# Hybrid decoder block on 8 cores: attention outputs of four remainders gathered in the score banks, and the division moved to GpSimd

**Profile.** One profiled execution on the slowest core, in us unless ns is written; L12 is line 12 of the kernel. 1 busy time (PEld: TensorE's weight loads), 2 busy tenths in 40 slices (PEclk: granted clock), 3 DMA queues, 4 the chain that ended last, 5 costly groups with the idle time before them and its releaser, 6 DMA issues.

```text
span 2069.0 us, 36278 instructions; the slowest of 8 cores (2058.4 to 2069.0 us)
## 1 busy us (share of the span) xinstructions
PE 1924.8 (93%) x11278; PEld 1011.5 (49%) x11496; DVE 935.0 (45%) x1965; ACT 854.4 (41%) x1710; POOL 388.8 (19%) x689
## 2 busy tenths in 40 slices
PE   4888888899998998879999999999999999999998
PEld 2556576444445676644444444444444444444443
DVE  6676678545564457754464223232313232222312
ACT  4655568524565556862252132322223232323211
POOL 6657766100002246620000200000000000000000
PEclk8989999999999999999999999999999999999999
DMA  7635367753244324575135993130302122131201
GB/s 183 177 79 143 121 211 203 144 162 131 82 136 122 100 76 152 158 147 160 58 101 128 193 173 112 31 112 11 102 32 92 51 63 81 31 112 32 92 1 62
DMA packets 128377, 225.32 MB, mean 109 GB/s; under 512 B 60352, under 2 KB 84544, under 8 KB 124096
## 3 DMA queue, kind: packets, MB, share of 16 engines
q1 hardware_dynamic: 118912, 176.32, 26.5%
q0 software_dynamic: 9280, 46.66, 13.2%
HBM read 202.27 MB, written 56.85 MB: 125 GB/s over the span
## 4 chain that ended last, share of the span: by engine, by line
PE 75%; DVE 7%; issue 5%; ACT 5%; DMA 4%; POOL 3%; SPq 1%; DVEq 0%; ACTq 0%; POOLq 0%
PE bank L1742 15%; PE bank L1749 15%; PE bank L1779 14%; PE bank L1371 9%; PE bank L1503 4%; PE bank L848 4%; PE bank L648 3%; PE bank L1476 2%; PE bank L1481 2%; PE bank L861 2%; DMA att<-ob 1%; DMA xst<-x 1%; PE bank L1469 1%; PE bank L906 1%; DVE bank L1121 1%
## 5 line engine op out<-in xcount | busy, mean ns | idle before, releaser
L1749 PE MATMUL bank<-h2fm,wgu 128*128 128x512 bf16 x1380 | 330.0, 379 | 1.5
L1742 PE MATMUL bank<-h2fm,wgu 128*128 128x512 bf16 x1380 | 330.0, 379 | 1.5
L1720 DVE TENSOR_TENSOR actb<-silu,bank 128x512 bf16<-128x512 f32 x176 | 121.0, 687 | 424.5 <-PE bank L1749 412.1
L1779 PE MATMUL bank<-wd,actb 128*128 128x512 bf16 x1315 | 289.4, 379 | 1.9 <-DVE xr L1700 0.5
L1684 ACT ACTIVATE silu<-bank 128x512 f32<-128x512 f32 x176 | 105.1, 597 | 407.0 <-PE bank L1742 406.7
L1371 PE MATMUL bank<-h_fm,dpw 128*128 128x512 bf16 x1000 | 234.2, 384 | 6.0 <-ACT sA L1517 4.6
L1742 PEld LDWEIGHTS bank<-h2fm,wgu 128*128 128x128 bf16 x1408 | 137.8, 98 | 166.1
L1749 PEld LDWEIGHTS bank<-h2fm,wgu 128*128 128x128 bf16 x1408 | 137.7, 98 | 166.2
L1779 PEld LDWEIGHTS bank<-wd,actb 128*128 128x128 bf16 x1342 | 131.3, 98 | 159.0 <-issue 1.0
L848 PE MATMUL bank<-wg,h_fm 128*128 128x512 bf16 x703 | 178.0, 393 | 8.3 <-issue 4.2
L1026 ACT ACTIVATE prob<-bank,ob 128x256 bf16<-128x256 f32 (+1 forms) x384 | 136.9, 427 | 107.0 <-DVE ob L1121 70.2
(11 more groups left out here) (192 smaller groups left out, 2669.5 us busy)
## 6 DMA issues: line engine op xcount, KB each, us to landing
xst<-x SPq DMA_DIRECT2D x32, 512.0 KB, 7.2
xres<-x SPq DMA_DIRECT2D x32, 512.0 KB, 5.7
x1buf<-xres SPq DMA_DIRECT2D x32, 512.0 KB, 3.8
xf<-x1buf SPq DMA_DIRECT2D x32, 512.0 KB, 4.3
xr<-x1buf SPq DMA_DIRECT2D x32, 512.0 KB, 3.4
out<-xr SPq DMA_DIRECT2D x32, 512.0 KB, 2.9
dpw<-wdp POOLq DMA_DIRECT2D x8, 1664.0 KB, 14.3
maty<-ssm_mats SPq DMA_DIRECT2D x16, 768.0 KB, 5.4
```

What stands on the lines that cost most here:

```text
L1720: e.tensor_tensor(out=AC3[:, c, :], in0=silu[m % 2][:], in1=banks[2 + m % 2][:, :], op=ALU.mult).then_inc(sg["f_act"], 1)
L1742: ins = e.matmul(banks[m % 2][:, :], lhsT=W[:, kc, cs], rhs=H2[:, kc, :], start=kc == 0, stop=kc == 7)
L1749: ins = e.matmul(banks[2 + m % 2][:, :], lhsT=W[:, 8 + kc, cs], rhs=H2[:, kc, :], start=kc == 0, stop=kc == 7)
L1779: ins = e.matmul(bF[k % 3][:, :], lhsT=AC3[:, c, i * 128:(i + 1) * 128], rhs=WDF[c][:, half * 512:(half + 1) * 512], start=c == 0, stop=c ...
```

**Timings so far.**

| | before |
|---|---|
| time, median of 3 (lowest to highest) | 2074.15 us (2073.71 to 2074.15) |
| profiled execution's own time | 2070.56 us |
| its span on the slowest core | 2069.0 us (cores 2058.4 to 2069.0) |
| PE busy | 1924.8 us (93%) |
| DVE busy | 935.0 us (45%) |
| ACT busy | 854.4 us (41%) |
| POOL busy | 388.8 us (19%) |
| window 290 to 365 us (last blocks, first sequence): PE, DVE, ACT, POOL busy | 62.24, 60.47, 62.30, 47.15 of 75 us |
| window 850 to 915 us (last blocks, second sequence): PE, DVE, ACT, POOL busy | 52.84, 39.34, 48.09, 31.38 of 65 us |

**Task.**

```python
def dilated_group_attention(q, k, v, window, dilation):   # per group: (128, 1), (512, 4), (2048, 16)
    ...
    s = jnp.einsum('bdnqhe,bdnkhe->bdnhqk', qb, kk).astype(jnp.float32) * (HEAD_DIM ** -0.5)
    ...
    m = jnp.max(s, axis=-1, keepdims=True)
    p = jnp.exp(s - m)
    l = jnp.sum(p, axis=-1, keepdims=True)
    o = jnp.einsum('bdnhqk,bdnkhe->bdnhqe', p, vv) / l
    lse = (m + jnp.log(l))[..., 0]
    ...

def reference(...):
        h = rmsnorm(x, norm_mix_g[layer])
        proj = h @ w_in[layer]
        ...
        q = partial_rope(qkv[:, :, 0], pos)
        k = partial_rope(qkv[:, :, 1], pos)
        ...
        alpha = jax.nn.softmax(jnp.stack(lses, axis=0), axis=0)
        attn = jnp.sum(alpha[..., None] * outs, axis=0).reshape(B, S, ATTN_OUT_W).astype(x.dtype)
        attn_d = attn @ w_attn_out[layer]
        ssm_out = s5_branch(u, ...)
        merged = (gate[:, :, 0] * attn_d.astype(jnp.float32)
                  + gate[:, :, 1] * ssm_out.astype(jnp.float32)).astype(x.dtype)
        x = x + merged @ w_out[layer]
        h2 = rmsnorm(x, norm_ffn_g[layer])
        ff = (jax.nn.silu(h2 @ w_ffn_gate[layer]) * (h2 @ w_ffn_up[layer])) @ w_ffn_down[layer]
        x = x + ff
    return rmsnorm(x, norm_final_g)
```

**Patch.** The product with the reciprocal of the row sums moves from VectorE to GpSimd (behind `rope` in its loop), with two buffers for the reciprocals. The transposed results of four consecutive remainders are written into the unused column ranges of the two score banks, and ScalarE copies them with two operations for every four blocks (one per bank), writing four adjacent columns of `attn_fm` per 16. The remainders of dilation 16 are taken in natural order. The transposes of a finished block (`attn_tr`) now come ahead of the scores of the block that is three later, and wait for other semaphores; the tail's order, the banks of the first three gate columns and their waits follow.

```diff
--- before.py
+++ after.py
@@ -30,7 +30,7 @@
 BLOCKS = []
 for _gi, (_w, _dil) in enumerate(GROUPS):
     _nb = (S // _dil) // 128
-    for _r in sorted(range(_dil), key=lambda r: (r % 4, r) if _dil == 16 else r):
+    for _r in range(_dil):
         for _n in range(_nb):
             BLOCKS.append((_gi, _dil, _r, _n, _r * _nb + _n))
 NBLK = len(BLOCKS)
@@ -143,7 +143,7 @@
         mx = [at(f"mx{i}", 60.375 + 0.0625 * i, 4, F32) for i in range(2)]
         dm = [at(f"dm{i}", 60.5 + 0.0625 * i, 4, F32) for i in range(2)]
         wst = [at(f"wst{i}", 60.625 + 0.0625 * i, 4, F32) for i in range(2)]
-        den = at("den", 60.75, 4, F32)
+        den = [at(f"den{i}", 60.75 + 0.0625 * i, 4, F32) for i in range(2)]
 
 
         s_bs = at("s_bs", 68, 1024, F32)
@@ -573,7 +573,7 @@
 
         bQK, bVT, bS2, bPT, bOB, bC = banks[0], banks[1], [banks[2], banks[3]], banks[4], banks[5], [banks[6], banks[7]]
         bV, bT = bVT[:, 0:256], bfv(bVT)[:, 512:1024]
-        bO65, bAT = bOB[:, 0:260], bfv(bOB)[:, 768:1024]
+        bO65 = bOB[:, 0:260]
         G1, G2 = 16, 32
 
         def tokv(ix, ap3):
@@ -880,6 +880,8 @@
                 lo = 0 if BLOCKS[ix][3] > 0 else 128
                 if q == 1 and ix == 0:
                     e.wait_ge(sg["d_x1"], 32)
+                if ix - 3 >= G2 + 4:
+                    e.wait_ge(sg["b_attn"], 2 * (q * 4 + (ix - 3 - G2) // 4))
                 for par in range(2):
                     if ix >= 1:
                         e.wait_ge(sg["b_exp"], 2 * (n - 1) + 1 + par)
@@ -916,8 +918,6 @@
                     e.wait_ge(sg["b_o"], q * 16 + ix)
                 elif ix > G1:
                     e.wait_ge(sg["b_fold"], q * 32 + ix - G1)
-                if ix >= G2 + 2:
-                    e.wait_ge(sg["b_attn"], q * 16 + ix - G2 - 1)
                 for h in range(4):
                     dst = bO65[:, h * 65:(h + 1) * 65]
                     vs = slice(h * 65, (h + 1) * 65)
@@ -927,13 +927,14 @@
                 ins.then_inc(sg["b_pv"], 1)
 
             def attn_tr(ix):
-                k = q * 16 + ix - G2
+                k, r_ = q * 16 + ix - G2, BLOCKS[ix][2]
                 e.wait_ge(sg["b_attm"], k + 1)
-                e.wait_ge(sg["b_fold"], q * 32 + min(ix + 2, NBLK) - G1)
-                if ix > G2:
-                    e.wait_ge(sg["b_attn"], k)
+                e.wait_ge(sg["b_exp"], 2 * (N0 + min(ix + 3, NBLK)))
+                if k >= 4:
+                    e.wait_ge(sg["b_attn"], 2 * (k // 4))
                 for j in range(2):
-                    ins = e.transpose(bAT[:, j * 128:(j + 1) * 128], attm[ix % 2][:, j * 128:(j + 1) * 128], identb[:])
+                    at = bfv(bS2[j])[:, (r_ % 4 // 2) * 512 + r_ % 2 * 128:(r_ % 4 // 2) * 512 + r_ % 2 * 128 + 128]
+                    ins = e.transpose(at, attm[ix % 2][:, j * 128:(j + 1) * 128], identb[:])
                 ins.then_inc(sg["b_attr"], 1)
 
             if q == 0:
@@ -955,11 +956,11 @@
                 proj(2)
             e.wait_ge(sg["smask_in"], 16 * (q + 1))
             for ix in range(NBLK):
+                if ix - 3 >= G2:
+                    attn_tr(ix - 3)
                 scores(ix)
                 if ix + 1 < NBLK:
                     transp(ix + 1)
-                if ix - 3 >= G2:
-                    attn_tr(ix - 3)
                 if q == 0 and ix + 4 < 16:
                     pe_a(e, ix + 4)
                 if q == 0 and ix in TURN_AT:
@@ -976,10 +977,10 @@
                 pe_c(e, q, 2 * ix + 1)
                 if ix >= 1:
                     pv(ix - 1)
-            attn_tr(NBLK - 3)
             pt(NBLK - 1)
             pe_c(e, q, T_TAIL)
             pe_gate_early(e, q, GATES_END[q][0])
+            attn_tr(NBLK - 3)
             pv(NBLK - 1)
             pe_c(e, q, T_TAIL + 1)
             attn_tr(NBLK - 2)
@@ -1038,13 +1039,14 @@
                 e.wait_ge(sg["b_pv"], N0 + ix + 1)
                 e.activation(out=ob[ix % 4][:, 0:260], in_=bO65, func=AF.Copy).then_inc(sg["b_o"], 1)
 
-            def attn_copy(ix):
-                r_ = BLOCKS[ix][2]
-                if q == 0 and ix == G2:
+            def attn_copy(m):
+                if q == 0 and m == 0:
                     e.wait_ge(sg["s_mats_out"], 8 * 64)
-                e.wait_ge(sg["b_attr"], q * 16 + ix - G2 + 1)
-                e.activation(out=AT3.rearrange("p j (i d) -> p j d i", d=16)[:, :, r_, :],
-                             in_=bAT.rearrange("p (j i) -> p j i", j=2), func=AF.Copy).then_inc(sg["b_attn"], 1)
+                e.wait_ge(sg["b_attr"], q * 16 + 4 * m + 4)
+                for j in range(2):
+                    e.activation(out=AT3[:, j, :].rearrange("p (i d) -> p i d", d=16)[:, :, 4 * m:4 * m + 4].rearrange("p i (k two) -> p i k two", two=2),
+                                 in_=bfv(bS2[j]).rearrange("p (k x) -> p k x", k=2)[:, :, 0:256].rearrange("p k (two i) -> p i k two", two=2),
+                                 func=AF.Copy).then_inc(sg["b_attn"], 1)
 
             if q == 0:
                 act_setup_powers(e)
@@ -1070,8 +1072,8 @@
                     act_mats_turn(e, TURN_AT[ix])
                 if 2 * ix in YT_AT[q]:
                     act_c(e, q, 2 * ix)
-                if ix - 3 >= G2:
-                    attn_copy(ix - 3)
+                if ix - 6 >= G2 and (ix - 6 - G2) % 4 == 0:
+                    attn_copy((ix - 6 - G2) // 4)
                 if 2 * ix not in YT_AT[q]:
                     act_c(e, q, 2 * ix)
                 if ix + 3 < NBLK:
@@ -1084,11 +1086,9 @@
                     if ix in K_AT:
                         act_mats_k(e, K_AT[ix])
                 act_c(e, q, 2 * ix + 1)
-            attn_copy(NBLK - 3)
             act_c(e, q, T_TAIL)
             act_c(e, q, T_TAIL + 1)
-            attn_copy(NBLK - 2)
-            attn_copy(NBLK - 1)
+            attn_copy(3)
 
         def dve_b(e, q):
             N0 = q * NBLK
@@ -1154,12 +1154,9 @@
                 k = q * 16 + ix - G2
                 O3 = heads(ob[ix % 4][:, 0:260])
                 e.wait_ge(sg["b_fold"], q * 32 + ix - G1 + 1)
-                e.reciprocal(out=den[:], in_=O3[:, :, 64]).then_inc(sg["b_den"], 1)
-                e.wait_ge(sg["b_den"], k + 1)
-                if ix >= G2 + 2:
-                    e.wait_ge(sg["b_attr"], k - 1)
-                e.tensor_tensor(out=heads(attm[ix % 2][:]), in0=O3[:, :, 0:64], in1=den[:].unsqueeze(2).to_broadcast([128, 4, 64]),
-                                op=ALU.mult).then_inc(sg["b_attm"], 1)
+                if k >= 2:
+                    e.wait_ge(sg["b_attm"], k - 1)
+                e.reciprocal(out=den[ix % 2][:], in_=O3[:, :, 64]).then_inc(sg["b_den"], 1)
 
             if q == 0:
                 dve_setup_powers(e)
@@ -1242,6 +1239,14 @@
                 e.tensor_tensor(out=heads(opr[p][:, 0:260]), in0=heads(st[ix % 4][:, 0:260]),
                                 in1=wst[p][:].unsqueeze(2).to_broadcast([128, 4, 65]), op=ALU.mult).then_inc(sg["b_mult"], 1)
 
+            def divide(ix):
+                k = q * 16 + ix - G2
+                e.wait_ge(sg["b_den"], k + 1)
+                if ix >= G2 + 2:
+                    e.wait_ge(sg["b_attr"], k - 1)
+                e.tensor_tensor(out=heads(attm[ix % 2][:]), in0=heads(ob[ix % 4][:, 0:260])[:, :, 0:64],
+                                in1=den[ix % 2][:].unsqueeze(2).to_broadcast([128, 4, 64]), op=ALU.mult).then_inc(sg["b_attm"], 1)
+
             def no_state():
                 for i in range(2):
                     e.memset(v4(P1[i])[:, :, 0:1], 0.0).then_inc(sg["c_x0"], 1)
@@ -1274,6 +1279,8 @@
                 if q == 0 and ix in E_AT:
                     for o, k in E_AT[ix]:
                         pool_e_step(e, o, k)
+                if ix - 2 >= G2:
+                    divide(ix - 2)
                 pool_c(e, q, 2 * ix)
                 pool_c(e, q, 2 * ix + 1)
                 if q == 0 and ix == 4:
@@ -1306,6 +1313,8 @@
                     e.wait_ge(sg["c_y"], 16 * (q + 1))
                     load_dp(e, 2)
                     load_dp(e, 3)
+            divide(NBLK - 2)
+            divide(NBLK - 1)
 
         def sp_b(e, q):
             if q == 0:
@@ -1358,7 +1367,7 @@
         def d_banks(tb, dc):
 
             if tb == 0:
-                return banks[{1: 7, 2: 3}.get(dc, 0)], banks[{1: 2}.get(dc, 6)], banks[1], banks[4], banks[5]
+                return banks[{1: 7, 2: 5}.get(dc, 0)], banks[{1: 1}.get(dc, 6)], banks[2 if dc == 0 else 7], banks[4], banks[3 if dc < 2 else 5]
             return banks[0], banks[1], banks[2], banks[3], banks[4]
 
         def o_bank(tb, i, half):
@@ -1382,7 +1391,10 @@
                 e.wait_ge(sg["c_ycopyD"], 4 * (q + 1))
                 e.wait_ge(sg["c_ycopyA"], 4 * (q + 1))
             if k == 3:
-                e.wait_ge(sg["b_exp"], 2 * (q + 1) * NBLK)
+                e.wait_ge(sg["b_evac"], (q + 1) * NBLK)
+                e.wait_ge(sg["b_qkT"], (q + 1) * NBLK)
+            if k == 4:
```

(11 more changed lines are left out.)

**Forecast.** No engine was full in each sequence's last sixteen blocks, bound by a ring of short steps over four engines. A 37 us loss, some 4 us back in the tail, other terms about nothing: 33 us slower, 2106 us, range 2082 to 2126.

**After the run.** Run time went up by 1.3%.

| | before | changed |
|---|---|---|
| time, median of 5 | 2073.71 us | 2102.03 us |
| ratio to before, 95% interval | | 1.0134 [1.012, 1.0148] |
| span of the profiled execution, slowest core | 2069.0 us | 2100.5 us |
| GpSimd's rescaling for block 35 starts (L1238; L1235 after) | 302.35 us | 303.32 us |
| the same for block 45, first sequence | 367.39 us | 384.66 us |

Some executions, of whatever kernel, ran in a slower state, with a lower clock on one die and some per cent longer (2286.54 us for one of the changed kernel's five): the medians count them, the ratios leave them out.

What follows compares the result with a forecast made beforehand.

Steps and rivals of the forecast that it cites:

- the scores begin 2.7 and 2.0 us later: Last sixteen blocks: scores wait for transposes and GpSimd's multiplication behind a rope, starting 2.7 and 2.0 us later than before.
- the ScalarE copy that is gone: Last sixteen blocks: without the 1.25 us copy in each block, evictions start perhaps 0.5 to 1 us sooner.
- a wait of 1.2 us for the fold: TensorE's transposes: their wait for the fold, about 1.2 us in every second block, goes away.
- 1.7 us: Blocks 35 to 45 of each sequence: loss kept per block, 22 x 1.7 = 37 us.
- The cost of the product: GpSimd's multiplication, taken over from VectorE's 0.54 us: costed like GpSimd's 128x260 product, 0.62 us.
- The tail: Last blocks, where no rope is left: gives back some 4 us over both sequences.
- the new order: TensorE's queue: transposes for block ix-3 now ahead of scores(ix), waiting for GpSimd's multiplication; said to be what decides.
- strongest rival: Last blocks: GpSimd done when scores come, 0.5 us saved in some 30 blocks, 2060 us; faster by over 0.2% given 0.09.

**Why the prediction was right, and where it was not.**

**The main cause.** The change is slower (2102.03 against 2073.71 us) because GpSimd's product with the reciprocals stands behind the rope of a later block in GpSimd's queue, while TensorE's transposes of that product stand ahead of the projection that feeds the next such rope. Transposes, scores, projection, eviction, rope, product and again transposes then form a ring that every block must walk once. TensorE waited 41.8 us for the product in 24 waits, where the kernel before had 16.4 us in 17 waits for VectorE ahead of the same transposes. Putting the product ahead of the rope on GpSimd, with all else of the change kept, gave 2060.4 us, 0.9947 [0.9929, 0.9966] of the time before: the ratio of 1.0134 to 0.9947 makes the one place in the queue worth 1.9%, about 39 us. The Trainium skill, "PSUM — Partial Sum Buffer", section "Engine vs sequencer instructions", says that the queues of ScalarE, VectorE and GpSimd are strictly first in, first out, and that TensorE's matmuls keep program order. The traces agree: in the changed kernel the product starts at 340.88, right behind the rope's last operation at 340.47; put ahead of the rope it was over at 329.26 with that rope starting at 329.64.

**The size of the loss per block: a sum that does not come out, and luck.** The prediction had the scores begin 2.7 and 2.0 us later in two blocks, by product and transposes behind a rope that already ended late; it took off 0.5 to 1 us for the ScalarE copy that is gone and said that a wait of 1.2 us for the fold in every second block goes too. These terms give 0.75 to 1.25 us a block, 17 to 28 us in 22 blocks. It kept 1.7 us, and so 37 us, without a reason for the difference. Measured between block 35 and block 45 of both sequences: 36.8 us more over 20 steps, 1.84 us each. TensorE's waits ahead of the transposes rose there from 9.6 to 36.7 us, by 27.1 us or 1.36 a step, a little above what the terms give; the rest is about what the clock took, below, and the prediction had no term for it. That 37 us met 36.8 so closely is therefore partly luck. The cost of the product was put at 0.62 us from a product of nearly the same size, and was 0.61.

**The tail.** The prediction had the blocks behind block 45, which have no rope ahead of the product, give back 4 us over both sequences. They gave back 2.2 and 4.1 us, 6.3 in all. With 1 us already lost at block 35, the traces add up to 1 + 36.8 - 6.3 = 31.5 us, the difference of the two spans; the medians differ by 28.3 us. The forecast was 2106 us, the measured time 2102.03.

**A step that was misplaced: the new order.** The prediction said that the transposes' new place ahead of the scores decides. It does not. With only the product moved to GpSimd, and the transposes left behind the scores, the kernel took 2093.44 us (ratio 1.01 [1.0076, 1.0125]), 20.9 us more than before: most of the loss without any reordering. With the product back on VectorE and all else of the change kept, the reordering too, it took 2065.17 us, no slower than before (0.9981 [0.9932, 1.0031]). The place of the product behind the rope is necessary for the loss. That the place of the transposes only lengthens the ring, by the scores and what stands around them, is read from the order of the queues; no run changes it alone.

**A term that was left out: the clock.** The loss per block was worked out at full clock. In the ring the granted clock of TensorE fell. From block 35 to block 45 of the first sequence, in the kernel before and in the changed one (start:end, length, busy us of five engines, granted clock, DMA share, GB/s):

```profile
302.35:367.39 65.04, 54.30 (x527) 42.50 (x536) 52.90 (x169) 54.34 (x115) 40.23 (x74) 1.00 0.69 184
...
303.32:384.66 81.34, 62.94 (x538) 45.47 (x537) 44.54 (x159) 45.88 (x108) 42.91 (x83) 0.92 0.57 148
```

In the second sequence it was 1.00 and 0.90. Windows of the changed kernel, projection matmuls only (length, busy us, granted clock):

```profile
334.70:338.20 3.50, 3.42 (x11) 0.57 0.91 350
343.20:345.30 2.10, 2.01 (x11) 1.00 0.07 26
```

The eight matmuls of one projection took 3.36 us at a granted 0.57, near the lower level of 1.2 GHz; at the full 2.4 GHz, one turn later, they took 1.92 us. The projection is inside the ring, so 1.4 us of that 9.45 us turn are the clock's. Of the 20 turns 8 have such a slow projection, of 3.07 to 3.62 us, and the kernel before has none there. Together they took 11.5 us longer than at 1.92 us each. With the 27.1 us of waits that makes 38.6 us, near the 36.8 measured; this split is an estimate from the traces, as no run holds the clock. What makes the clock fall is not shown. The waits of TensorE just before the slow projections were 1.54 to 4.25 us, those before the others 0.86 to 2.15, so that one wait does not decide it. Over all eight cores the clock from 303 to 360 us was 0.97 to 1.00 before, 0.88 to 0.94 with the change, 0.85 to 0.97 with only the product moved, and 0.97 to 1.00 with the change and the product ahead of the rope: it was lower where the ring was.

**The way to the other side.** The prediction's strongest rival was that the product would be ready when the scores come, for 2060 us. That happened only with the product put ahead of the rope, at 2060.4 us. So the gain that the change was capable of is about 12 us, and the ring ate it and 28 us more.

**What to carry to other kernels.**

When an operation moves to another engine, its duration is the lesser part: ask which entry of that queue it stands behind, what that entry waits for, and whether the consumer of the moved operation stands ahead of it in a third queue; if so, the software pipeline has lost a stage and its depth turns into a ring. Put the operation that finishes an old block ahead of the one that prepares a new block; here this one move was worth about 39 us. Where TensorE comes to wait more, look at its granted clock over the same blocks too: here it went from 1.00 to 0.92 and 0.90, and an estimated 11.5 of 36.8 us lay in projections that ran slower, beside the waits themselves.

**What the runs showed of the hardware.**

- ScalarE's copy of 256 bf16 elements per partition from PSUM into every sixteenth column took 1.26 us; 512 elements written as four adjacent columns out of sixteen took 0.60 us, as much as the plain eviction of 512 columns (0.59 us). That is 4.9 against 1.2 ns per element. The read side changed as well: the old copy read its 256 elements in the order in which they lie in the bank, the new one takes them from four places of the bank in turn, and was fast all the same. That makes the write pattern the likely cause, but it is not isolated. The Trainium skill, "SBUF — State Buffer", section "Door 1: The DMA port swizzle (why `[64,N]` ≈ `[32,N]`)", describes 16-byte lines in SBUF, with a penalty for each access that crosses to a new line. By that rule the old copy touches a new line per element and the new one a line for four elements; the direction of the measured difference agrees with it, and 0.60 us beside the plain eviction's 0.59 shows no penalty left at four elements a line.
- TensorE's granted clock fell to 0.57 for a stretch of 3.5 us and was back at 1.00 one block later; a 1.92 us projection took 3.36 us in it. A wait of 1.62 us came before this one, but waits of up to 2.15 us came before projections at full clock.
- VectorE's product took 0.42 us at best and up to 1.39 us; in the kernel before, the long ones began while GpSimd's 2.49 us product pair (L787) ran and ended 0.27 to 0.28 us behind it, in each of the six of the first sequence (one from 327.18 to 328.49, the pair from 325.72 to 328.21). In the second sequence one that began inside such a pair, at 848.98, took 0.42 us, and the pair 2.73 us. GpSimd's own product took 0.61 us, and 0.73 us in the six cases in which it began while VectorE's scan ran (at 331.31 and 348.19 us of the changed kernel, for two).
